# Low parts of the last eight query weight blocks: subtracted by VectorE instead of GpSimd

### What is the reference?

```python
def peer(h, w_q, sub_keys, u_tab, v_tab):
    q = (hf @ w_q).reshape(n, PEER_HEADS, 2, PEER_DKEY // 2)
    s = jnp.einsum('nhpd,pkd->nhpk', q, sub_keys)
    s_top, i_top = lax.top_k(s, K)
    cand = s_top[:, :, 0, :, None] + s_top[:, :, 1, None, :]
    ...
    best, pos = lax.top_k(cand.reshape(n, PEER_HEADS, K * K), K)
    ...
    g = softmax_f32(best)
    ...
        u = jnp.take(u_tab, ic, axis=0)
        a = jax.nn.gelu(jnp.einsum('cd,chkd->chk', hc, u), approximate=False)
        v = jnp.take(v_tab, ic, axis=0)
        return jnp.einsum('chk,chkd->cd', a * gc, v)
```

### What was edited?

Blocks 0 to 7 keep their subtraction on GpSimd. Those of blocks 8 to 15 move to VectorE's stream, ahead of the dots of the group that holds slot `block_at(c-2)+2`; there VectorE waits for the high part of block c. A new semaphore counts them, and TensorE and the load of the next raw block wait for it from there on. GpSimd makes blocks 6 and 7 ahead of the gathers, as before.

```diff
+    def wait_low(eng, n):
+        if n <= C0 + 2:
+            eng.wait_ge(low_ready, n)
+        else:
+            eng.wait_ge(low_by_dve, n - C0 - 2)
...
-                sp.wait_ge(low_ready, 2 * (r - 1))
+                wait_low(sp, 2 * (r - 1))
...
-        for c in range(2, C0):
+        for c in range(2, C0 + 2):
             block_low(c)
 
         for n in range(N_SLOTS):
-            if n == 0:
-                block_low(C0)
-                block_low(C0 + 1)
-            for c in range(C0 + 2, HP):
-                if n == block_at(c - 2) + NE + 2:
-                    block_low(c)
...
+        def block_low(c):
+            dve.wait_ge(high_ready, c + 1)
+            split = lambda z: z.rearrange("p (k n) -> p k n", k=KT)
+            dve.tensor_tensor(split(w_parts[c % 2][1][:]), raw[:, c // 2 % 2, :, (c % 2) * P:(c % 2 + 1) * P],
+                              split(w_parts[c % 2][0][:]).bitcast(f32), ALU.subtract).then_inc(low_by_dve, 1)
...
+            for c in range(C0 + 2, HP):
+                if block_at(c - 2) + 2 in (GS * g - 1, GS * g):
+                    block_low(c)
             for n in range(GS * g, GS * (g + 1)):
                 dot(n)
...
-                    pe.wait_ge(low_ready, c + 1)
+                    wait_low(pe, c + 1)
```

More of the change, by code:

```diff
@@ L1300, in peer @@
     raw_in = [sem(f"wq_in{i}") for i in range(2)]
-    high_ready, low_ready = sem("wq_high_ready"), sem("wq_low_ready")
+    high_ready, low_ready, low_by_dve = sem("wq_high_ready"), sem("wq_low_ready"), sem("wq_low_by_vector")
     h_high, h_low = sem("h_high"), sem("h_low")
```

### What did one profiled run look like?

One profiled execution on the slowest core, in us unless ns is written; L12 is line 12 of the kernel. 1 busy time (PEld: TensorE's weight loads), 2 busy tenths in 40 slices (PEclk: granted clock), 3 DMA queues, 4 the chain that ended last, 5 costly groups with the idle time before them and its releaser, 6 DMA issues. The chain is left out here.

```text
span 3292.9 us, 36419 instructions
## 1 busy us (share of the span) xinstructions
PE 2274.0 (69%) x13236; PEld 1188.8 (36%) x13236; DVE 2003.1 (61%) x4957; ACT 890.9 (27%) x2054; POOL 1340.9 (41%) x905
## 2 busy tenths in 40 slices
PE   5999899887755655555665555499887576555655
PEld 3577577675411111111111111157686533111111
DVE  2334812366577787778777776534514677778775
ACT  1212732213222222222222221222543232222221
POOL 1213043414544444444444444233165355544441
PEclk8999999988977677778677778699998788777777
DMA  7712012317899999999999999573134499999997
GB/s 289 307 39 103 14 65 90 128 53 265 329 422 421 421 421 421 421 421 421 421 421 417 417 421 419 214 280 115 39 112 151 177 421 400 421 421 421 421 421 299
DMA packets 140360, 978.02 MB, mean 297 GB/s; under 512 B 18064, under 2 KB 19122, under 8 KB 23700
## 3 DMA queue, kind: packets, MB, share of 16 engines
q0 software_dynamic: 110592, 805.36, 59.2%
q1 hardware_dynamic: 26576, 169.29, 13.8%
q10 hardware_dynamic: 3012, 1.04, 0.1%
HBM read 974.48 MB, written 1.15 MB: 296 GB/s over the span
## 5 line engine op out<-in xcount | busy, mean ns | idle before, releaser
L1713 PE MATMUL ps<-arena 64*64 64x512 f32 x6144 | 1089.6, 842 | 806.2 <-ACT arena L1465 804.7
L1403 POOL DMA_INDIRECT arena<-in_peer_rows,arena x768 | 893.0, 1163 | 1023.4 <-PE ps L1713 919.1
L1601 DVE SCALAR_TENSOR_TENSOR arena<-arena 128x1024 f32<-128x1024 f32 x768 | 934.7, 1226 | 363.7 <-DMA arena<-in_peer_rows,arena 362.1
L1713 PEld LDWEIGHTS ps<-arena 64*64 64x64 f32 x6144 | 252.7, 173 | 1611.3 <-ACT arena L1465 1305.1
L640 POOL TENSOR_TENSOR mixer_w_low<-arena,mixer_w_high 128x2048 fp32r<-128x2048 f32 x66 | 308.7, 4677 | 501.1 <-ACT mixer_w_high L662 501.0
L1465 ACT ACTIVATE arena<-ident,arena 128x64 f32<-128x64 f32 x768 | 225.4, 340 | 412.4 <-DVE arena L1626 412.4
L1494 ACT ACTIVATE arena<-arena 128x2 f32<-128x2 f32 x384 | 77.9, 203 | 910.8 <-DVE arena L1601 910.2
L1626 DVE TENSOR_TENSOR arena<-arena 128x2 f32<-128x2 f32 x384 | 83.1, 216 | 150.1 <-ACT arena L1494 142.4
L360 PE MATMUL ps<-mixer_h_high,mixer_w_high 128*128 128x512 f32 (+1 forms) x704 | 152.7, 361 | 22.0 <-ACT mixer_h_high L295 11.9
L662 ACT ACTIVATE mixer_w_high<-arena 128x2048 fp32r<-128x2048 f32 x66 | 125.8, 1907 | 90.1 <-PEq L1009 85.8
L360 PE MATMUL ps<-mixer_h_low,mixer_w_high 128*128 128x512 f32 (+1 forms) x704 | 142.2, 346 | 0.0
(11 more groups left out here) (224 smaller groups left out, 3041.2 us busy)
## 6 DMA issues: line engine op xcount, KB each, us to landing
arena<-in_w_in SPq DMA_DIRECT2D x54, 1024.0 KB, 4.8
arena<-in_w_ada SPq DMA_DIRECT2D x48, 1024.0 KB, 7.6
arena<-in_peer_w_q SPq DMA_DIRECT2D x16, 1024.0 KB, 4.9
arena<-in_peer_rows,arena POOLq DMA_INDIRECT x768, 23.0
arena<-in_w_out SPq DMA_DIRECT2D x8, 1024.0 KB, 4.7
arena<-mod SPq DMA_DIRECT2D x12, 512.0 KB, 5.8
arena<-in_na_bias SPq DMA_DIRECT2D x2, 2048.0 KB, 9.6
arena<-in_w_br_a SPq DMA_DIRECT2D x4, 1024.0 KB, 4.8
```

The lines of the kernel that those rows point to most:

```text
L1403: pool.indirect_dma_start(out=rows[buf_of(n)], out_offset=None, in_=table, in_offset=bass.IndirectOffsetOnAxis(ap=idx[:, t % 2, s:s + 1], ...
L1601: dve.scalar_tensor_tensor(out=rows[b][:, 0:D], in0=rows[b][:, 0:D], scalar=1.0, in1=h2[:, t, :], op0=ALU.mult, op1=ALU.mult, accum_out=ac ...
L1713: ins = pe.matmul(acc(t)[side, bank, :], diag[own, n % ND, :], rows[b][own, D + half * 512:D + (half + 1) * 512], start=n % SLOTS == 0, st ...
```

### What were the times without the change?

| | before |
|---|---|
| median (range) | 3297.11 us (3295.66 to 3297.63) |
| profiled execution | 3294.66 us, span 3292.9 us |
| busy: PE, DVE, ACT, POOL | 2274.0, 2003.1, 890.9, 1340.9 us |
| POOL low parts, L1376 | 32, 77.7 us, mean 2430 ns |
| POOL gathers, L1403 | 768, 893.0 us busy, 805.36 MB |
| DVE dots, L1601 | 768, mean 1226 ns |
| mean granted TensorE clock | 0.825 |

### Did it help?

Change in run time: +0.74%.

The changed kernel takes 3318.41 us (median of five runs, 3315.32 to 3327.72) against 3297.11 us before (five runs, 3292.45 to 3302.41). The ratio is 1.0074, 95% interval 1.0061 to 1.0088: slower by 24 us by the ratio, 21 us by the medians.

What follows compares the result with a forecast made beforehand. TensorE was taken to bound the first layer's early stretch, the DMA engines the last layer's. Four stalls of 4.3 us, 17 us, less some 3 us, made plus 14 us, with 0 in the last layer: 3310 us, range 3299 to 3319.

Steps and rivals of the forecast that it cites:

- TensorE bounds the first layer's early stretch and the DMA engines the last layer's: First layer's early stretch: TensorE works 14.65 of 15 us, DMA share 0.85; last layer's same stretch: DMA full at 1.01.
- a full queue hid them: Last layer: eleven buffers and a full DMA queue hide a 5 us stall, costing 0, give or take 3 us.
- Four blocks of 4.3 us, 17 us: First layer, before slots 6, 12, 18, 24: VectorE's wait delays the scores and so TensorE, 4 x 4.3 = 17 us.
- The sum: First layer: 17 us of delays in four blocks, less some 3 us, gives plus 14 us; last layer 0.
- Less some 3 us, hidden or won back: First layer: some 3 us of the 17 us loss is hidden or won back from VectorE's collisions with GpSimd's subtractions.
- A stretched product like that of 2.35 us: VectorE's 128x2 product meeting a GpSimd subtraction took 2.35 us against 0.16 alone; in the first layer a query block hides it.
- The way to the other side: Stalls hide under gathers' transfers; lifted collisions and earlier gathers give eight times about 1 us per layer: 3289 us; faster-by-over-0.2% chance 0.08.

### Why the direction was right and the size too small

The main cause: in the first layer four of the eight moved subtractions make VectorE wait for a high part before the two dots of the very group whose GELU ScalarE runs next. ScalarE then waits for VectorE (3.58 us before the first such GELU), TensorE for ScalarE's copies of the scores (4.55 us), and TensorE is what bounds that stretch; behind each pause it also runs at the 1.2 GHz level for 3.2 to 6.3 us. The stretch took 125.2 us instead of 102.3, 22.9 of the some 24 us that the kernel lost. With the same subtractions on VectorE one group later the kernel took 3291.93 us instead of 3318.41; with nothing but the wait added to the old kernel it took 3330.51 us, against 3296.26 us without it.

- **That TensorE bounds the first layer's early stretch and the DMA engines the last layer's: right.** The nine steps from one query block's result to the next grew in just the four places with a wait, to 125.2 from 102.3 us in all. The change in the last layer alone ran at a ratio of 0.9993 (0.9983 to 1.0003). VectorE's waits are there too, 2.1 to 5.7 us each, but the DMA share stayed at 0.95 to 1.01 through them: a full queue hid them, as said. No run varied the number of buffers.
- **Four blocks of 4.3 us, 17 us: right for the sum of TensorE's pauses, partly by luck.** They are 4.55, 5.04, 4.36 and 6.00 us; before, the last of the four places already had one of 3.87 us, behind two loads of function tables on ScalarE, which the forecast didn't see. That is 16.1 us more, 4.0 a block, but three blocks lie above the 4.3 and the fourth, at 2.1, far below.
- **The sum priced a block by its delay alone, and this is where it failed: the slower clock behind a pause stood in it at nothing.** The four steps together grew by 22.9 us, 6.8 more than the pauses. When TensorE went on, the granted clock was at 0.50, the 1.2 GHz level, or fell to it during the scores, and stayed there for 5.4, 3.2, 3.4 and 6.3 us; the scores, the slot and the first third of the next query ran up to 1.8 times as long, 0.9, 0.9 and 0.7 us more in the first block. In the four blocks that is 2.5, 1.5, 1.6 and 1.3 us more than before, together the 6.8. The Trainium skill, page "TensorE: Matmul & The Clock Gate", section "What's actually happening", has the array at one of two clocks, 1.2 GHz when idle and 2.4 GHz when busy. By that page, the trace agrees: 1.00 before the pause, 0.50 after it.
- **Less some 3 us, hidden or won back: wrong, it was about 1 us.** The five steps without a wait agree with those of before to 0.02 us, although GpSimd no longer stretches VectorE's instructions there. A stretched product like that of 2.35 us (0.16 alone) stood in the shadow of a query block, so that lifting it returned nothing. One stood on the chain, in the last of the four places, with 1.17 us: with the subtractions one group later TensorE's pause there was 2.86 us instead of 3.87. That 1 us is already inside the 16.1. The Trainium skill, page "SBUF — State Buffer", section "SBUF: two separate sides", states that a VectorE instruction with two inputs in SBUF and a GpSimd instruction that reads SBUF hold a shared pair of ports in turn, the second blocked until the first ends. The stretched product agrees: it started 0.1 us after a GpSimd subtraction of 2.41 us and took 2.35 us. It is a price only on the chain that someone waits for.
- With the terms as measured the sum is 16.1 + 6.8 = 22.9 us in place of 17 - 3 = 14, that is 3320 us in place of 3311 (given as 3310). The ratio gives 24 us.
- **The way to the other side** (only the lifted collisions and earlier gathers count, 3289 us) did not happen here. Its sum doesn't come out either: eight times 1 us in each of two layers would be 3281 us. But its gain is partly real: with the subtraction one group later the kernel was 4.6 us faster than before. The ratio's interval leaves between 1 and 8 us for it; in the profiled executions 1.0 us of it is in the first layer's early stretch and 2.7 us in the last layer.

Left open: in the profiled executions the time from the first layer's last gather to the last layer's first, most of it the mixer, which the change doesn't touch, was 543.8 us against 538.6, and 544.3 with the wait alone, but 537.5 to 540.0 in the other three variants. No run takes that apart.

### What carries over to other kernels?

When an instruction moves to another engine's queue, look at what its wait now stands in front of. If the engine that it waits for will next need something from behind that wait, two engines that ran side by side run in turn; one group further down the same work was free, and even brought 4.6 us (1 to 8). Price a pause of TensorE, where TensorE is the bound, as the pause plus what follows at the lower clock: here four pauses, 4.0 us longer than before on average, cost 5.7 us each. In these runs that extra came behind pauses of only 2 to 3 us as well, so the number of pauses counts beside their length.

### What did the runs show that was not expected?

- The wait without the work (3330.51 us) was dearer than the change with it (3318.41 us). GpSimd's subtractions, paced by the gathers, slide into the delayed chain, and a 128x16 operation of VectorE beside one took 2.27 us instead of 0.17. And with them the waits cost 11 us in the last layer, where the change cost nothing.
- The granted clock fell to 0.50 behind short pauses of TensorE too, and not always at once. With the subtraction behind the two dots, the pauses were 2.26, 2.89, 2.06 and 3.71 us. Behind the first, eight score matmuls took 1.70 us; behind the second and third they took 1.16 us, at full clock, and the slow stretch began with the slot that followed. Each pause of 2.06 to 2.89 us cost 1.5 to 1.6 us on top of itself; in the changed kernel those of 4.36 and 5.04 us cost 1.6 and 1.5, that of 4.55 us 2.5.
- VectorE makes a low part of 128x1024 in 1.22 us, GpSimd in 2.4 us.
